# Shift and scale of layer 0 as columns from eight buffered weight pieces, and a block's pool inputs ahead of its gates

**Profile.** The page is one execution under the profiler, slowest core; times in us unless marked ns, Lnnn a source line. Parts: engine busy times, 40 slices in busy tenths (PEclk is TensorE's granted clock), DMA queues, the critical chain, the costliest instruction groups (busy, mean ns, idle before and its releaser), DMA issues.

```text
span 1678.1 us, 28701 instructions; the slowest of 8 cores (1669.0 to 1678.1 us)
## 1 busy us (share of the span) xinstructions
PE 1559.5 (93%) x9122; PEld 768.3 (46%) x9122; DVE 871.4 (52%) x1650; ACT 682.6 (41%) x1550; POOL 289.4 (17%) x339
## 2 busy tenths in 40 slices
PE   4788999999799999999877999999979999999997
PEld 1244444555444444444433444455544444444443
DVE  1266565666544344344678656556663334434455
ACT  5163515667532222222556352366763222222244
POOL 1010001334301101000443000023441001100036
PEclk9889999999899999999999999999999999999999
DMA  8944303000616375452964022300036105233056
GB/s 255 201 90 71 56 1 51 1 1 2 106 22 88 45 107 66 62 76 27 220 226 95 2 38 43 51 2 1 1 57 82 27 1 64 26 38 51 1 187 227
DMA packets 101909, 116.19 MB, mean 69 GB/s; under 512 B 8950, under 2 KB 89414, under 8 KB 100740
## 3 DMA queue, kind: packets, MB, share of 16 engines
q0 software_dynamic: 80368, 56.99, 25.5%
q1 hardware_dynamic: 21396, 57.37, 10.6%
HBM read 151.54 MB, written 19.78 MB: 102 GB/s over the span
## 4 chain that ended last, share of the span: by engine, by line
PE 79%; DVE 8%; issue 4%; DMA 4%; ACT 3%; POOL 1%; SPq 1%; DVEq 0%; ACTq 0%; POOLq 0%
PE bank L347 71%; DMA arena<-w_in 2%; PE bank L630 2%; DMA arena<-ada_w 1%; DVE arena L1354 1%; PE bank L607 1%; PE bank L609 1%; DVE arena L1172 1%; DVE arena L1366 1%; PE bank L615 1%; PE bank L644 1%; DVE arena L1387 1%; DVE arena L1338 1%; DMA arena<-sgla 1%; DVE arena L1374 1%
## 5 line engine op out<-in xcount | busy, mean ns | idle before, releaser
L347 PE MATMUL bank<-arena 128*128 128x512 bf16 (+2 forms) x7456 | 1390.1, 345 | 15.6 <-DVE arena L1209 5.2
L347 PEld LDWEIGHTS bank<-arena 128*128 128x128 bf16 (+1 forms) x7456 | 634.2, 99 | 720.7 <-issue 51.1
L1320 DVE TENSOR_TENSOR arena<-bank,arena 128x512 f32<-128x512 f32 (+1 forms) x240 | 142.8, 599 | 319.3 <-PE bank L347 313.3
L933 ACT ACTIVATE arena<-bank 128x512 f32<-128x512 f32 (+1 forms) x240 | 125.2, 523 | 445.6 <-PE bank L347 220.5
L1466 POOL TENSOR_SCALAR arena<-arena 128x256 bf16<-128x256 f32 x120 | 108.6, 922 | 43.9 <-DVE arena L1279 43.9
L1521 POOL TENSOR_TENSOR arena<-arena 128x1024 f32<-128x1024 f32 (+1 forms) x34 | 85.7, 2521 | 156.8 <-DVE arena L1338 88.2
L1223 DVE TENSOR_TENSOR arena<-arena,bank 128x512 bf16<-128x512 bf16 (+1 forms) x80 | 46.0, 593 | 76.1 <-ACT bank L839 76.1
L1441 POOL DMA_DIRECT2D arena<-w_in x22 | 19.7, 899 | 301.6 <-PE bank L347 139.6
L1297 DVE SCALAR_TENSOR_TENSOR arena<-bank,arena 128x256 bf16<-128x256 f32 (+1 forms) x136 | 56.4, 477 | 29.3 <-ACT arena L894 28.5
L839 ACT ACTIVATE bank<-bank 128x512 f32<-128x512 f32 (+1 forms) x80 | 39.4, 508 | 70.2 <-PE bank L347 70.1
L1366 DVE SCALAR_TENSOR_TENSOR arena<-bank,arena 128x512 f32<-128x512 f32 (+1 forms) x68 | 47.9, 745 | 34.5 <-ACT arena L980 34.5
(11 more groups left out here) (140 smaller groups left out, 1260.0 us busy)
## 6 DMA issues: line engine op xcount, KB each, us to landing
arena<-w_in POOLq DMA_DIRECT2D x22, 1024.0 KB, 15.0
arena<-xin SPq DMA_DIRECT2D x32, 512.0 KB, 11.1
arena<-w_in POOLq DMA_DIRECT2D x24, 512.0 KB, 14.8
arena<-ada_w SPq DMA_DIRECT2D x8, 1024.0 KB, 13.8
arena<-ada_w POOLq DMA_DIRECT2D x8, 1024.0 KB, 15.3
x1s<-arena SPq DMA_DIRECT2D x16, 512.0 KB, 4.7
arena<-x1s SPq DMA_DIRECT2D x16, 512.0 KB, 5.6
y<-arena SPq DMA_DIRECT2D x16, 512.0 KB, 3.9
```

The lines of the kernel that those rows point to most:

```text
L347: ins = pe.matmul(out, lhsT=lhs(k), rhs=rhs(k), start=(k == 0), stop=(k == n - 1))
L933: act.activation(out=gsg[i][:, 0:Wd], in_=banks[bank("M.g", l, dm, bi, i)][:, 0:Wd], func=AF.Sigmoid).then_inc(*ev("act_M", "M.sig", l, dm ...
L1320: dve.tensor_tensor(out=t_, in0=p, in1=gsg[i][:, 0:Wd], op=ALU.mult).then_inc(*ev("dve_M", "M.mul", l, dm, bi, i))
```

**Old kernel.**

| what | us |
|---|---|
| median of three runs | 1678.24 (1677.72 to 1680.15) |
| profiled execution | 1679.62, span 1678.1 |
| TensorE busy | 1559.5 (93%) |
| VectorE busy | 871.4 (52%) |
| ScalarE busy | 682.6 (41%) |
| transfers of the hardware queue | 57.37 MB |
| transfers of the software queue | 56.99 MB |

**Task.**

```python
def mixer_layer(x, c, pool_hist, gla_state, pos0, lp):
    shift, scale, gate = ada_modulation(c, ada_w, ada_b)   # silu(c) @ W_ada + b_ada, in three
    h = rmsnorm(x, pre_g) * (1.0 + scale) + shift
    z = h @ w_in
    a, g_a, u, v_b, g_b, q, k, v_c, g_c, z_lr, g_m = split_cols(z)
    y_a, new_hist = pool_mixer(a, pool_hist, pos0, pool_w, pool_scale)
    y_a = y_a * jax.nn.silu(g_a)
    y_b, v_rows = sgu_mixer(u, v_b, sgu_g, sgu_w, sgu_b)
    y_b = y_b * jax.nn.silu(g_b)
    ...
    m = gm_a * (y_a @ w_oa) + gm_b * (y_b @ w_ob) + gm_c * (y_c @ w_oc)
    x = x + gate * rmsnorm(m @ w_out, post_g)
    return x, new_hist, new_state, v_rows
```

**Change tried.** The eight pieces each get a buffer of their own (four lie where three later weights go, so the first of these waits until shift and scale are formed). TensorE multiplies each piece as the stationary operand with the two columns of the condition, 16 products of 128 by 128 for a piece, so that shift and scale come out as columns; the copies out and the 16 transposes are gone. The x tiles come as four ahead of the pieces, four behind them, and nine after the gate's weight has landed; tiles 4 to 7 are transposed after the pool inputs of block 0. In layer 0 the four pool inputs of block 0 run first, each product waiting only for the k-th part of the modulated block, and then the gates; late x work moves one step on. Two vectors of scales that were loaded element by element come with the rows of the biases instead.

```diff
     w(0, "a", 0 * K8, K8, ("adaw", 4))
     w(0, "ga", 1 * K8, K8)
-    w(0, "vb", 2 * K8, K8)
+    w(0, "vb", 2 * K8, K8, ("ada.full",))
...
         adach = [r([128, 2048], F32) for _ in range(4)]
+        r = Region(arena, WA_O + 2 * K8, WA_O + 6 * K8)
+        adach += [r([128, 2048], F32) for _ in range(4)]
...
         def pe_head(pe):
 
-            pe.wait_ge(*at("identb"))
+
             pe.wait_ge(*at("scT"))
-            for t in range(4):
-                pe_x0(pe, t)
-            ab = [fill(pe, "main", ("ada", 0, cg), ("ada.row", cg)) for cg in range(4)]
+            b = fill(pe, "main", ("cols",), ("modc.add",))
             for c in range(8):
                 pe.wait_ge(*at("adaw", c))
-                for cg in range(4):
-                    ins = pe.matmul(banks[ab[cg]][0:2, :], lhsT=scTf[:, c, :], rhs=adach[c % 4][:, cg * 512:(cg + 1) * 512],
-                                    start=(c == 0), stop=(c == 7))
-                    if c == 7:
-                        ins.then_inc(*ev("pe_ada", "ada.full", 0, cg))
-                if c < 7:
-                    ins.then_inc(*ev("pe_ada", "ada.mm", c))
+                for j in range(16):
+                    ins = pe.matmul(banks[b][:, 2 * j:2 * j + 2], lhsT=adach[c][:, j * 128:(j + 1) * 128], rhs=scTf[:, c, :],
+                                    start=(c == 0 and j == 0), stop=(c == 7 and j == 15))
+                if c == 7:
+                    ins.then_inc(*ev("pe_ada", "ada.full"))
+                if c == 0:
+                    pe.wait_ge(*at("identb"))
                 if c < 4:
-                    pe_x0(pe, 4 + c)
-            pe.wait_ge(*at("ada.row", 1))
-            pe.wait_ge(*at("ada.row", 3))
-            b = fill(pe, "main", ("cols",), ("modc", 0, 0))
-            for j in range(16):
-                ins = pe.transpose(out=banks[b][:, 2 * j:2 * j + 2], in_=modr[0:2, j * 128:(j + 1) * 128],
-                                   identity=ident_f[0:2, 0:2])
-            ins.then_inc(*ev("pe_ada", "cols.full"))
+                    pe_x0(pe, c)
+                if c == 4:
+                    pe_adr(pe, 0)
 
         def pe_late(pe, it):
 
-            for t in {5: (8, 9, 10, 11), 8: (16, 12, 13, 14), 9: (15,)}.get(it, ()):
+            for t in {0: (4, 5, 6, 7), 6: (8, 9, 10, 11), 9: (16, 12, 13, 14), 10: (15,)}.get(it, ()):
...
+                    if l == 0 and it == 0:
+                        for j in range(4):
+                            pe_A_a(pe, l, j)
+                        pe_late(pe, 0)
+                    elif l == 1 or it >= 4:
+                        pe_A_a(pe, l, it)
                     if it == 0:
                         pe.wait_ge(*at("w", l, "ga"))
                     b = fill(pe, "main", ("A.g", l, it), ("A.silu", l, it))
                     mm8(pe, banks[b][:, 0:Wd], lambda k: wg[:, k, gs], lambda k: hT[:, k, c0:c0 + Wd]).then_inc(
                         *ev("pe_A", "A.full.g", l, it))
-                    if l == 0:
+                    if l == 0 and it > 0:
                         pe_late(pe, it)
                 elif it < 18:
                     pe_A_y(pe, l, it)
+
+        def pe_A_a(pe, l, it):
+
+            bi, g = AORD[it // 4], it % 4
+            c0, Wd, tl = BLOCKS[bi]
+            wa = W[l, "a"]
+            if it == 0:
+                pe.wait_ge(*at("w", l, "a"))
+            b = fill(pe, "main", ("A.a", l, it), ("A.copied", l, it))
+            for k in range(8):
+                if g == 0:
+                    pe.wait_ge(*(at("P0.hTk", 0, bi, k) if l == 0 else at("P0.hT", 1, tl[-1])))
+                ins = pe.matmul(banks[b][:, 0:Wd], lhsT=wa[:, k, g * 128:(g + 1) * 128], rhs=hT[:, k, c0:c0 + Wd],
+                                start=(k == 0), stop=(k == 7))
+            ins.then_inc(*ev("pe_A", "A.full.a", l, it))
...
+            for t in {4: (8, 9), 5: (10, 11), 7: (16, 12), 8: (13, 14, 15)}.get(it, ()):
...
+                    if l == 0 and it == 0:
+                        for j in range(4):
+                            act_A_a(act, l, j)
+                        for t in (4, 5, 6, 7):
+                            act_x0_raw(act, t)
+                    elif l == 1 or it >= 4:
+                        act_A_a(act, l, it)
...
         def dve_head(dve):
-            for t in range(8):
+            for t in range(4):
                 dve_x0_xn(dve, t)
-            for cg in (2, 3):
-                dve.wait_ge(*at("ada.full", 0, cg))
-                dve.tensor_copy(out=modr[:, cg * 512:(cg + 1) * 512], in_=banks[bank("ada", 0, cg)][0:2, :]).then_inc(
-                    *ev("dve_ada", "ada.row", cg))
-            dve.wait_ge(*at("cols.full"))
-            dve.wait_ge(*at("adc"))
+            dve_adr(dve, 0)
+            dve.wait_ge(*at("adc", 0))
+            dve.wait_ge(*at("ada.full"))
             mc, ad = modcs[0], adcs[0]
             dve.tensor_tensor(out=mc[:, 0:16, :], in0=banks[bank("cols")][:, 0:32].rearrange("p (j s) -> p j s", s=2),
                               in1=ad[:, 0:16].unsqueeze(2).broadcast_to([128, 16, 2]), op=ALU.add).then_inc(
@@ -1057,13 +1074,14 @@
                                      op1=ALU.mult).then_inc(*ev("dve_ada", "modc", 0, 0))
             dve.wait_ge(*at("modc", 0, 0))
             dve_x0_mod(dve, 0)
-            dve_x0_mod(dve, 1)
+            for t in range(4, 8):
+                dve_x0_xn(dve, t)
 
         def dve_late(dve, it):
 
-            for t in {5: (8, 9, 10, 11), 8: (16, 12, 13, 14), 9: (15,)}.get(it, ()):
+            for t in {6: (8, 9, 10, 11), 9: (16, 12, 13, 14), 10: (15,)}.get(it, ()):
                 dve_x0_xn(dve, t)
-            for bi in {7: (2,), 10: (4,), 11: (3,)}.get(it, ()):
+            for bi in {2: (1,), 7: (2,), 11: (4,), 12: (3,)}.get(it, ()):
...
-            sp.dma_start(out=pscale, in_=pool_scale[l].rearrange("(g p) -> p g", p=128),
-                         allow_slow_non_contiguous=True).then_inc(*evd("small", "small", l))
-            sp.dma_start(out=sgug_c, in_=sgu_g[l].rearrange("(g p) -> p g", p=128),
-                         allow_slow_non_contiguous=True).then_inc(*evd("small", "small", l))
...
+        def sp_adarows(sp, l):
+            for r0, src, n in ((0, ada_b, 24), (24, pre_g, 8), (32, post_g, 8), (40, pool_scale, 4), (44, sgu_g, 4)):
+                sp.dma_start(out=adr[l][r0:r0 + n, :], in_=src[l].rearrange("(j p) -> j p", p=128)).then_inc(
+                    *evd("adr%d" % l, "adr", l))
+
+        def sp_ada0(sp, c):
+            sp.dma_start(out=adach[c], in_=ada_w[0][c * 128:(c + 1) * 128, 0:2048]).then_inc(
+                *evd("adaw%d" % c, "adaw", c))
 
         def sp_x0(sp, t):
             c0, R = TILES[t]
@@ -1562,20 +1578,25 @@
 
         def sp_program(sp):
             sp.dma_start(out=crow, in_=c2).then_inc(*evd("crow", "crow"))
-            for dst, src in ((ident_f, k_ident), (masku, k_masku), (invc, k_invc), (e16, k_e16)):
+            sp.dma_start(out=ident_f, in_=k_ident).then_inc(*evd("ident", "ident"))
+            for t in range(4):
+                sp_x0(sp, t)
+            for c in range(4):
+                sp_ada0(sp, c)
+            sp_adarows(sp, 0)
+            for dst, src in ((masku, k_masku), (invc, k_invc), (e16, k_e16)):
                 sp.dma_start(out=dst, in_=src).then_inc(*evd("consts", "k.ident"))
-            sp_adarows(sp)
-            for t in range(8):
+            for c in range(4, 8):
+                sp_ada0(sp, c)
+            for t in range(4, 8):
                 sp_x0(sp, t)
-            for c in range(8):
-                if c >= 4:
-                    sp.wait_ge(*at("ada.mm", c - 4))
-                sp.dma_start(out=adach[c % 4], in_=ada_w[0][c * 128:(c + 1) * 128, 0:2048]).then_inc(
-                    *evd("adaw%d" % (c % 4), "adaw", c))
-            for t in XLATE[0:4]:
+            sp_adarows(sp, 1)
+
+            sp.wait_ge(*at("w", 0, "ga"))
+            for t in XLATE[0:8]:
                 sp_x0(sp, t)
             sp_small(sp, 0)
-            for t in XLATE[4:]:
+            for t in XLATE[8:]:
                 sp_x0(sp, t)
```

More of the change, by code:

```diff
@@ L211, in emit_program @@
         scTf = rc([128, 8, 2], F32)
-        adcs = [rc([128, 40], F32) for _ in range(2)]
+        adcs = [rc([128, 48], F32) for _ in range(2)]
         smask = rc([128, 512], BF16)
@@ L215, in emit_program @@
         WT = rc([128, 4, 128], BF16)
-        pscale = rc([128, 4], F32)
         sgug_bc = rc([128, 512], F32)
@@ L219, in emit_program @@
         sgub_bc = rc([128, 512], F32)
-        sgug_c = rc([128, 4], F32)
         wa2a = rc([128, 512], F32)
@@ L228, in emit_program @@
         stgs = [Region(arena, SC_O + 4096, EX_O)([128, 4, 128], F32), Region(arena, MT_O + 24576, CO_O)([128, 4, 128], F32)]
-        r = Region(arena, YC_O, MT_O)
-        modr = r([2, 2048], F32)
-        adr = [r([40, 128], F32) for _ in range(2)]
+        r = Region(arena, EX_O, ARENA_B)
+        adr = [r([48, 128], F32) for _ in range(2)]
         r = Region(arena, YC_O + 4 * NT * 2, MT_O)
```

(56 more changed lines are left out.)

**Effect.** The kernel now needs 0.93% more time.

The changed kernel takes 1695.40 us (median of four runs, 1694.22 to 1697.07) against 1677.98 us before: a ratio of 1.0093, 95% interval 1.0077 to 1.0109. It is 17.4 us slower. The profiled execution took 1697.07 us, with a span of 1695.1 us on its slowest core.

What follows compares the result with a forecast made beforehand. The prediction took the kernel's start to be bound by transfers. Gains of 9 us (transfers) and 5 us (work ahead), less 4 us of stall and slow clock, gave 10 us less: 1668.5 us, range 1661 to 1675.5.

Steps and rivals of the forecast that it cites:

- the slow clock: TensorE at the kernel's start: a longer time at the lower clock level was to cost 1 to 2 us.
- The price of a piece: Column products at the start: two 70 ns passes per product, 2.2 us a piece, about 4 on the slow clock; keeps up.
- The losing side: Column products at 190 ns a pass: 6.1 us a piece, gates near 85 us, about 1684 us; chance of slower 0.05.
- The transfers: Before the first gate, hardware queue bytes fall from about 15.4 to 12.7 MB: about 9 us less, gate near 65 us.
- the forecast 10: Whole kernel: gains of 14 us less costs of 4 us, so 10 us less time.
- Three pool inputs done ahead: Stage A, block 0: three more pool inputs done by the first gate's start, 5 us of further work.
- VectorE's modulation of block 1: Standing between block 0's scans on VectorE, it was estimated to cost a 2 us stall.

Runs made afterwards that it cites:

- the upper halves: Changed kernel reading only the upper half of each modulation weight float, as bfloat16, by the same products: 1679.88 us, ratio 0.9942 to the kernel before.

**Why the prediction was wrong.**

The main cause: as stationary operand a piece of float weights costs TensorE 6.93 us in place of 3.59, all of it at the lower level of its clock (1.2 GHz, the slow clock of the prediction), and eight of them, 55 us in all, hold the first pool input until 76.4 us, 11.8 us later than before (means over the cores). The change makes the kernel 0.93% slower (17.4 us); with the row form put back and all else kept it is 0.31% faster than before, and the column form alone, put into the kernel before, makes that 0.85% slower.

- *The price of a piece: the step that failed.* The prediction took the kernel to be bound by transfers at its start and held that the column form keeps up, at 70 ns for each of two passes of a product, so 2.2 us for a piece, or 4 us on a slow clock. The 70 ns came from transposes of two partitions. The passes took 216 ns, on the slow clock, and a piece 6.93 us. On the fast clock 32 other float loads of 128 by 128 took 3.7 us, 116 ns each, so a piece would take about 3.7 us there: an estimate, since no run has the column form on the fast clock.
- *The slow clock, counted at 1 to 2 us: too small, and the second half of the same failure.* TensorE worked from 16.7 to 74.9 us without a pause, and its durations stayed those of 1.2 GHz until 79.2 us: products of 512 columns started every 0.43 us up to then and every 0.22 us after. In the kernel before the clock rose at 31.9 us, inside the first piece, which took 6.03 us; the later ones took 3.6 us.
- *Why twice the row form: the clock.* Either way 2,048 float columns of a piece go through TensorE twice. Before the clock rose a pass of 512 moving columns took 0.85 us, 1.67 ns for a column, and a pass of 128 columns as weights 216 ns, 1.69 ns for a column: the same. After it rose the row form took 0.43 us, 0.84 ns for a column. The column form never saw that level. Why its work left the clock low was not tried.
- *The losing side.* The prediction gave the slower outcome a chance of 0.05, with 190 ns for a pass from 40 other float loads, so 6.1 us for a piece. That this came near 6.93 was luck: the 190 ns is the duration of one load on the fast clock, where loads overlap, and the passes took 216 ns because the clock was slow. Its 1684 us had gates near 85 us, and they came at 86.5 us; of the 11 us more, 5 are work that the sum counted as done ahead and stage A did not give back, and 2.6 the beginning of stage B.
- *The transfers: sooner than forecast.* The first gate was forecast to start near 65 us because its weight would land about 9 us sooner. It had landed by 59.6 us, where the gate of before had waited for it until 73.7. But TensorE came to the gate only at 86.5 us. With the weights read as bfloat16 by the same products the first gate starts at 63.6 us on the mean of the cores, where it started at 71.5 before. That kernel is 0.58% faster than the kernel before, but on cores 0 to 3 only 5.5 us (1672.7 for 1678.2), and its first product with the spatial weights comes 6.2 us sooner: about 6 us of the forecast 10, even with products that keep up.
- *Three pool inputs done ahead, worth 5 us: not found.* From the first pool input to the transposes of the spatial weights in stage B it takes 101.2 us, where it took 99.0 before, though the wait of 2.3 to 5.0 us for the gate's weight is gone. Four tiles' transposes (1.95 us) now lie in it, and VectorE's modulation of block 1 ahead of the third scan makes the third group's matrix wait 3.14 us (2 us were forecast). With the row form back and with the upper halves it takes 100.5 and 101.3 us, so it comes with the new order and not with the column form. With the column form alone, in the old order and with the weights already there, the stretch takes 95.2 us. How much of the difference is the order of stage A and how much the x tiles held back was not tried.
- *Not foreseen:* 2.6 us at the beginning of stage B, where the bias rows of layer 1 take one bank of eight more. With their transposes moved to the start, the stretch is 27.5 us again, as before, and the time moved by less than can be told.

**What to carry to other kernels.**

To price a product that swaps its operands, take a row of the same type, the same number of partitions and a real product, and ask at which level of the clock it will run; a transpose of two partitions says nothing of a float weight load. Where a trace has no clock record, the durations of products of a known form tell the level, and a printed 1.00 does not. A float matrix used once against two columns was cheaper here as the moving operand, with which the clock rose, or as bfloat16 weights: per piece 3.59 and 0.56 us against 6.93. When transfers are made faster, look at which engine stands next in line: TensorE was already working 3.6 us for each piece, about as fast as pieces came.

**What the runs showed of the hardware that was not expected.**

A float product of 128 by 128 with two columns takes 433 ns (6.93 us for 16) and the same product on bfloat16 halves, read at a step of two elements, 35 ns (0.56 us for 16), both at the lower level of the clock: a factor of 12, where the two records of a float product account for two. The Trainium skill, page "TensorE: Matmul & The Clock Gate", section "Weight-path perf modes — Fast Weight Load (FWL) and DoubleRow", says that the fast weight load is on for 128 weights whose type is not FP32. The trace agrees with that rule, with 216 ns for a float pass against at most 35 ns for a bfloat16 load and its product. The section "LDWEIGHTS (loading the stationary operand)" of the same page of the Trainium skill gives the number of columns divided by 1.2 in ns, 107 ns for 128 columns. At a granted clock of 1.00 the trace comes near it, with 116 ns (32 float loads in 3.7 us). At the lower level the float passes took twice that, 216 ns, and there the measurement decides.

TensorE's clock stayed at its lower level, 1.2 GHz, through 58 us of work without a pause, in which weight loads filled its time and only two columns moved behind each. It rose at 79.2 us, with products of 512 moving columns running since 76.4 us. In the kernel before, with the row form, it rose at 31.9 us, inside the first piece, which had started at 26.9 us.
